# Slot rows and weights of a mixture of experts: a one-hot product per block, or a table written once

### What does this kernel compute?

```python
scores = jax.nn.sigmoid(h @ w_router)
...                                             # four of eight groups of experts are kept
_, e_idx = lax.top_k(masked, 6)
w_sel = jnp.take_along_axis(scores, e_idx, axis=-1)
w_sel = w_sel / jnp.sum(w_sel, axis=-1, keepdims=True) * 2.5
...
tok_buf = jnp.zeros((n_rows,), jnp.int32).at[dest].set(tok_flat[order])     # the slots
w_buf = jnp.zeros((n_rows,), jnp.float32).at[dest].set(w_flat[order])
...
def expert_block(args):
    tok, wt, e = args
    xb = h[tok]
    yb = swiglu(xb, w1[e], w3[e], w2[e])        # (silu(xb @ w1) * (xb @ w3)) @ w2
    return yb * wt[:, None]
...
return jnp.zeros_like(h).at[tok_buf].add(ys)
```

### Which lines change?

A table in DRAM, `tab_d`, holds a row number and a weight for every slot of up to 116 blocks. GpSimd first fills it with defaults. VectorE picks, for each token and each of its six experts, the weight (`r_entry_weights`, in portion 3) and the place in the table (`r_entry_places`, in portion 4), and GpSimd writes the 6,144 entries with 48 indexed DMAs of 128 entries, between the gathers and scatters of the first blocks (`enter`, `TURNS`). At the end of block 4's turn the table is read back to SBUF as `tab`. Blocks 0 to 6 get their slots as before; from block 7 on row numbers come from `tab`, copied by GpSimd, and the weights from `tab` from block 5's turn on, in which `hidden` of block 4 is computed.

```diff
@@ -1255,8 +1265,9 @@
                         hidden_turn(b)
                     reached(pe, s_xg[b], 16 * mine)
                     rows_in(b)
-                    reached(pe, s_slot, i + 2)
-                    find_slots(i + 2, b)
+                    if isinstance(i, int):
+                        pe.wait_ge(s_slot, i + 2)
+                        find_slots(i + 2, b)
                     if not first:
                         reached(pe, s_ehe, i - 1)
                         reached(pe, s_ey, i - 2)
@@ -1595,6 +1606,7 @@
                 step(ts(rsm[:, WS, NT:2 * NT], rsm[:, WS, NT:2 * NT], ROUTED_SCALE, None, ALU.mult))
                 step(tt(rs1[:], rs1[:], bc(rsm[:, WS, NT:2 * NT].unsqueeze(2), [P, NT, NE]), ALU.mult))
+                r_entry_weights()
                 step(v.tensor_copy(wparts[:, :, 0, :], rs1[:]))
                 step(tt(rs1[:], rs1[:], wparts[:, :, 0, :], ALU.subtract))
                 step(v.tensor_copy(wparts[:, :, 1, :], rs1[:]))
@@ -1633,6 +1645,28 @@
                 step(v.tensor_copy(ends[:], rsm[0:1, PE_, :]))
                 ts(eblk_i[:], eblk[:, 0:1], float(NE - 1), None, ALU.min).then_inc(s_tab, 1)
+            def picked(of, out):
+
+                for h in range(2):
+                    t4 = slice(4 * h, 4 * h + 4)
+                    shape = [P, NT // 2, NE, TOP_K]
+                    step(tt(eqv[:], eq6[:, t4], bc(of[:, t4].unsqueeze(3), shape), ALU.mult))
+                    step(v.tensor_reduce(out[:, t4], eqv[:].rearrange("c i e k -> c i k e"), AX.X, ALU.add))
+
+            def r_entry_weights():
+                dve.wait_ge(s_rc, 3)
+                picked(rs1, ent_w[:, :, :, 1])
+
+            def r_entry_places():
+
+                a_, b_ = pos6[:, 0], pos6[:, 1]
+                picked(dest, a_.rearrange("c (i k) -> c i k", k=TOP_K))
+                step(ts(b_, a_, 1.0 / P, -(P - 1.0) / (2 * P), ALU.mult, ALU.add))
+                step(ts(b_, b_, ROUND, None, ALU.add))
+                step(ts(b_, b_, ROUND, None, ALU.subtract))
+                step(ts(a_, a_, float(TB), None, ALU.mult))
+                v.scalar_tensor_tensor(place[:], b_, 1.0 - P * TB, a_, ALU.mult, ALU.add).then_inc(s_ent, 1)
+
             def onehot(i, b):
                 e = dve.value_load(blk_row[0:1, bass.ds(i, 1)], min_val=0, max_val=NE - 1)
@@ -1676,7 +1710,7 @@
                 slots(1, 1)
             portions = {0: [r_groups], 1: [r_group_choice, r_top], 2: [r_select, r_selected],
-                        3: [r_ranks, r_weights], 4: [r_blocks], 6: [first_slots], 7: [second_slots]}
+                        3: [r_ranks, r_weights], 4: [r_blocks, r_entry_places], 6: [first_slots], 7: [second_slots]}
             for i in range(NT + 1):
                 if i:
                     b = (i - 1) % 2
@@ -1723,36 +1757,35 @@
             n_blocks = dve.value_load(nblk[0:1, 0:1], min_val=NE, max_val=MAX_BLOCKS)
             n_less_2 = dve.value_load(nblk[0:1, 1:2], min_val=NE - 2, max_val=MAX_BLOCKS - 2)
-            def hidden(b):
-                v.scalar_tensor_tensor(hid[b][:], sil[b][:], held_w[b][:, 0:1], ps[:, b, FE:2 * FE],
+            def hidden(i, b):
+                w = held_w[b][:, 0:1] if isinstance(i, int) else \
+                    tab_w.rearrange("p t w -> p (t w)")[:, bass.ds(2 * i + 1, 1)]
+                v.scalar_tensor_tensor(hid[b][:], sil[b][:], w, ps[:, b, FE:2 * FE],
                                        ALU.mult, ALU.mult).then_inc(s_eh, 1)
-
-            def pick_rows(i, b):
-                v.tensor_copy(row_id[b][:], ids[:, bass.ds(i, 1)]).then_inc(s_rid, 1)
             def pair(j):
                 for i, b, stored in ((2 * j + 1, 1, j - 1), (2 * j + 2, 0, j)):
                     reached(dve, s_esl, i)
-                    hidden(1 - b)
+                    early = isinstance(i, int)
+                    if not early:
+                        dve.wait_ge(s_tabd, 16 * (2 + NT * TOP_K))
+                    hidden(i - 1, 1 - b)
                     turned_low(i, b)
-                    reached(dve, s_slot, i + 2)
-                    hold(i, b)
-                    slots(i + 2, b)
-                    if not (isinstance(i, int) and i == 1):
-                        reached(dve, s_sc[b], 16 * stored)
-                        pick_rows(i - 2, b)
-                    onehot(i + 3, 1 - b)
+                    if early:
+                        dve.wait_ge(s_slot, i + 2)
+                        hold(i, b)
+                        slots(i + 2, b)
+                        if i + 3 <= 6:
+                            onehot(i + 3, 1 - b)
                     new_expert(dve, i + 1, weights_low)
             pairs(dve, n_blocks, pair)
             last = (n_blocks // 2) * 2
             dve.wait_ge(s_esl, last + 1)
-            hidden(0)
+            hidden(last, 0)
             dve.wait_ge(s_sc[1], 16 * (n_less_2 // 2))
-            pick_rows(last - 1, 1)
             dve.wait_ge(s_sc[0], 16 * (n_blocks // 2))
-            pick_rows(last, 0)
             dve.wait_ge(s_fbc, 32)
             for i in range(NT):
@@ -1869,6 +1902,13 @@
             step.run(p.affine_select(out=lowg[:], in_=lowg[:], compare_op=ALU.is_gt, fill=0.0, base=0,
                                      pattern=[[1, NGRP], [-1, NGRP]], channel_multiplier=0))
             step.settle()
+            step.run(p.iota(ent[:, :, :, 0], [[1, NT], [0, TOP_K]], base=0, channel_multiplier=NT,
+                            allow_small_or_imprecise_dtypes=True))
+            step.run(p.iota(tab[:, :, 0], [[0, TB]], base=SEQ, channel_multiplier=1,
+                            allow_small_or_imprecise_dtypes=True))
+            step.run(p.memset(tab_w[:, :, 1], 0.0))
+            step.settle()
+            p.dma_start(tab_d.rearrange("(p t) w -> p t w", t=TB), tab[:]).then_inc(s_tabd, 16)
             p.memset(pwt[:, 0, 0:1], 0.0).then_inc(s_rc, 3)
@@ -1878,20 +1918,32 @@
                                      bounds_check=SEQ - 1, oob_is_err=False)\
                  .then_inc(s_xg[b], 16)
-            def scatter(b):
-                p.indirect_dma_start(out=ffn_d[b], out_offset=bass.IndirectOffsetOnAxis(ap=row_id[b][:, 0:1], axis=0),
+            def scatter(b, rows):
+                p.indirect_dma_start(out=ffn_d[b], out_offset=bass.IndirectOffsetOnAxis(ap=rows, axis=0),
                                      in_=yo[b][:], in_offset=None, compute_op=ALU.add).then_inc(s_sc[b], 16)
             gp.wait_ge(s_h2st[0], 16 * 4)
             gp.wait_ge(s_h2st[1], 16 * 4)
             gp.wait_ge(s_zst, 16 * (NT + 2))
-            gp.wait_ge(s_tab, 1)
+            def enter(n0, n1):
+
+                gp.wait_ge(s_tabd, 16 * (1 + n0))
+                for n in range(n0, n1):
+                    i, k = n // TOP_K, n % TOP_K
+                    p.indirect_dma_start(out=tab_d, in_=ent[:, i, k, :], in_offset=None,
+                                         out_offset=bass.IndirectOffsetOnAxis(ap=place[:, n:n + 1], axis=0))\
+                     .then_inc(s_tabd, 16)
+
+            gp.wait_ge(s_ent, 1)
             for b in range(2):
                 step(p.memset(xg[b][:], 0.0))
+            enter(0, 6)
             gp.wait_ge(s_slot, 1)
             gather(0)
+            enter(6, 14)
             gp.wait_ge(s_slot, 2)
             gather(1)
+            enter(14, 18)
             gp.wait_ge(s_slot, 3)
             gp.wait_ge(s_xgt, 1)
             gather(0)
@@ -1899,41 +1951,55 @@
             gp.wait_ge(s_syst[1], 16 * 4)
             n_blocks = gp.value_load(nblk[0:1, 0:1], min_val=NE, max_val=MAX_BLOCKS)
+            def row_of_table(i, o):
+                p.tensor_copy(o[:], tab[:].rearrange("p t w -> p (t w)")[:, bass.ds(2 * i, 1)]).then_inc(s_tick, 1)
+
             def settled(n):
                 reached(gp, s_tick, n)
                 tt(pwt[:, 2, 0:1], pwt[:, 3, 0:1], pwt[:, 3, 0:1], ALU.mult).then_inc(s_tick, 1)
             def pair(j):
-                for i, b, ticks in ((2 * j + 1, 1, 4 * j - 1), (2 * j + 2, 0, 4 * j + 1)):
-                    first = isinstance(i, int) and i == 1
-                    reached(gp, s_slot, i + 3)
+                for i, b, ticks in ((2 * j + 1, 1, 8 * j), (2 * j + 2, 0, 8 * j + 4)):
+                    if isinstance(i, int):
+                        gp.wait_ge(s_slot, i + 3)
+                        gp.wait_ge(s_xgt, i + 1)
+                        gather(b)
+                        if i > 1:
+                            gp.wait_ge(s_ey, i - 1)
+                            scatter(b, ids[:, i - 2:i - 1])
+                        enter(*TURNS[i - 1])
+                        continue
                     reached(gp, s_xgt, i + 1)
-                    settled(0 if first else ticks)
+                    row_of_table(i + 2, slot_id[b])
+                    settled(ticks + 1)
                     gather(b)
-                    if first:
-                        continue
                     reached(gp, s_ey, i - 1)
-                    reached(gp, s_rid, i - 1)
```

(42 more changed lines are left out.)

### What did one profiled run look like?

How to read it: one execution, slowest core, us unless ns; L and a number is a source line. 1 busy time by engine, 2 the same in 40 slices (tenths; PEclk the granted TensorE clock), 3 DMA queues, 4 the chain that set the end, 5 groups by cost and what they waited for, 6 DMA issues and landing times.

```text
span 1587.8 us, 24910 instructions
## 1 busy us (share of the span) xinstructions
PE 1470.7 (93%) x5963; PEld 923.0 (58%) x5964; DVE 956.1 (60%) x1897; ACT 594.9 (37%) x887; POOL 424.1 (27%) x496
## 2 busy tenths in 40 slices
PE   5898999999999999899999999999999999999930
PEld 3465444445444444577777777777777777777610
DVE  5364466510243264777787787677667777688739
ACT  5101001021311211555565565455445555566512
POOL 0891000000000000133333333333333334334410
PEclk9898999999999999899999999999999999999965
DMA  8531333310430341789899899889878789899763
GB/s 305 162 91 65 120 120 118 135 40 0 161 124 40 134 184 63 282 289 359 266 340 362 273 371 323 259 279 307 291 238 301 248 307 339 270 360 365 250 204 153
DMA packets 115429, 353.11 MB, mean 222 GB/s; under 512 B 22905, under 2 KB 59706, under 8 KB 90178
## 3 DMA queue, kind: packets, MB, share of 16 engines
q1 hardware_dynamic: 89482, 279.30, 46.0%
q0 software_dynamic: 24192, 68.71, 19.2%
q10 hardware_dynamic: 1720, 4.67, 0.8%
HBM read 310.21 MB, written 61.36 MB: 234 GB/s over the span
## 4 chain that ended last, share of the span: by engine, by line
PE 86%; DVE 6%; DMA 3%; issue 2%; ACT 1%; SPq 1%; ACTq 0%; DVEq 0%; POOLq 0%; POOL 0%
PE ps L1233 18%; PE ps L1005 15%; PE ps L1219 9%; PE ps L1217 9%; PE ps L1218 9%; PE ps L1082 6%; PE ps L1205 5%; PE ps L1161 3%; PE ps L964 2%; PE ps L921 2%; PE ps L1182 1%; PE ps L1224 1%; PE ps L1142 1%; DMA w2t<-in_w 1%; PE ps L1132 1%
## 5 line engine op out<-in xcount | busy, mean ns | idle before, releaser
L1713 DVE TENSOR_TENSOR w_parts<-w_raw,w_parts (+1 forms) x256 | 296.5, 1220 | 47.0 <-ACT w_parts L810 39.0
L1233 PE MATMUL ps<-w2t,hidT 128*128 x664 | 307.9, 607 | 4.7 <-ACT hidT L852 4.7
L1217 PE MATMUL ps<-w_parts,xgh 128*128 (+1 forms) x664 | 294.6, 444 | 5.9 <-DVE xgl L1704 5.9
L810 ACT ACTIVATE w_parts<-w_raw (+1 forms) x256 | 249.7, 1046 | 57.0 <-issue 36.1
L1219 PE MATMUL ps<-w_parts,xgl 128*128 (+1 forms) x664 | 262.2, 395 | 0.0
L1218 PE MATMUL ps<-w_parts,xgh 128*128 (+1 forms) x664 | 259.9, 391 | 0.0
L1005 PE MATMUL ps<-hT,win 128*128 128x512 f32 x576 | 251.4, 593 | 1.5 <-ACT U L699 0.8
L1233 PEld LDWEIGHTS ps<-w2t,hidT 128*128 128x128 f32 x664 | 120.3, 191 | 125.9 <-issue 125.9
L1905 POOL TENSOR_TENSOR pwt<-pwt 128x1 f32<-128x1 f32 x165 | 58.7, 356 | 477.8 <-DVE slot_id L1656 335.3
L1005 PEld LDWEIGHTS ps<-hT,win 128*128 128x128 f32 x576 | 107.9, 190 | 132.2 <-issue 131.0
L1882 POOL DMA_INDIRECT ffn_d<-yo,row_id x83 | 176.1, 2122 | 20.7 <-issue 20.4
(11 more groups left out here) (323 smaller groups left out, 1501.1 us busy)
## 6 DMA issues: line engine op xcount, KB each, us to landing
w_raw<-in_w SPq DMA_DIRECT2D x128, 1024.0 KB, 10.1
w2t<-in_w SPq DMA_DIRECT2D x64, 1024.0 KB, 11.7
wada<-in_w_ada SPq DMA_DIRECT2D x16, 1024.0 KB, 5.4
win<-in_w_in SPq DMA_DIRECT2D x18, 512.0 KB, 6.4
ada<-in_w_ada SPq DMA_DIRECT2D x4, 2048.0 KB, 17.1
ffn_d<-zrow SPq DMA_DIRECT2D x10, 512.0 KB, 5.0
ffn<-ffn_d SPq DMA_DIRECT2D x10, 512.0 KB, 9.1
x_tok<-in_x SPq DMA_DIRECT2D x8, 512.0 KB, 6.5
```

The lines of the kernel that those rows point to most:

```text
L810: a.activation(w_parts[:, bass.ds(high_of(e) + n * (W13 // 4), W13 // 4)], raw[:, bass.ds(low_of(e) - W_LO + n * (W13 // 4), W13 // 4)], A ...
L1217: t.matmul(ps[:, b, :], xgh[b][:, k, :], high[:, :, k, :], start=(k == 0), stop=False)
L1233: mm = t.matmul(ps[:, bank + n, :], hidT[b][:, k, :], w[:, bass.ds(third(e) * FK + k, 1), n * 512:(n + 1) * 512], start=(k == 0), stop=(k ...
L1713: tt(w_parts[:, bass.ds(low, W13 // 4)], raw[:, bass.ds(low - W_LO, W13 // 4)], w_parts[:, bass.ds(high_of(e) + n * (W13 // 4), W13 // 4)] ...
```

### How fast was the old version?

| | |
|---|---|
| time, median of 3 runs | 1588.2 us (1586.25 to 1589.53) |
| time of the profiled execution; its span | 1589.55 us; 1587.8 us |
| busy: PE, DVE, ACT, POOL | 1470.7 us (93%), 956.1 (60%), 594.9 (37%), 424.1 (27%) |
| 600 to 640 us: PE busy; granted clock; DMA share | 37.37 us of 40; 1.00; 0.18 |
| 640 to 680 us | 33.32 us of 40; 0.87; 0.83 |
| 800 to 1000 us | 200.00 us of 200; 1.00; 0.97 |
| 1000 to 1200 us | 200.00 us of 200; 1.00; 0.83 |
| 1200 to 1400 us | 200.00 us of 200; 1.00; 0.91 |
| 1400 to 1510 us | 106.77 us of 110; 1.00; 0.93 |

### What was expected?

TensorE was taken as the bound in the expert loop. The terms summed as 1588.2 - 16.4 + 14 + 12 + 3 = 1600.8 us; prediction 1601 us, range 1587 to 1615.

### What happened to the run time?

Run time went up by 2.3%.

The changed kernel takes 1623.46 us (median of 4 runs, 1622.51 to 1624.14), the kernel before 1587.22 us beside it: a ratio of 1.0227 (95% interval 1.0210 to 1.0245), 36 us slower. The profiled spans are 1622.3 and 1587.8 us, 34.5 us apart.

The account below looks back on a forecast made before the run.

Parts of the forecast that it names:

- The table: GpSimd's 30 writes in four turns bring the table back near 720 us, TensorE wants block 5's rows near 709: plus 12 us.
- The selections: Two `picked` calls on VectorE, about 14.4 us, stand before `hidT` copies and stall TensorE 6.4 and 7.7 us: plus 14 us.
- The slot products: Eight products on TensorE, 0.21 us a block, dropped from 78 blocks of the expert loop: minus 16.4 us.
- DMA may keep a little of the gain: DMA, 0.91 to 0.97 busy in most of the expert loop, may hold back some gain; no size given.
- The clock: TensorE's granted clock falls after the pauses from selections and table: plus 3 us.
- The way to the other side: Slot products cost TensorE their whole 0.34 us, 26.5 in all, and the table arrives in time: 1575.7 us; faster given 0.13.

Follow-up runs that it names:

- three variants: The changed kernel with the table used from block 11 (1613.93 us), with selection products stored experts innermost (1622.76 us), or with the table used from block 19 (1600.59 us).

### Why was the prediction wrong?

The prediction was 1601 us with a range of 1587 to 1615; the kernel takes 1623.5. Its direction was right, but each of the larger terms was mis-sized, and all to the same side. The main cause of the slower time is that TensorE stands in three pauses that the making of the table brings: two behind VectorE's selections, which alone cost about 19 us, and one behind GpSimd's writes, which costs 22.7, against a net 9.8 us that the dropped slot products give back. Between the two profiled spans that reads: block 5's gathered rows are turned 21.7 us later (721.98 against 700.32; 19.7 of it with the selections alone), the step from block 5 to block 6 takes 32.99 us instead of 10.34 (+22.7), the 76 steps to block 82, the last, win 13.2, and the stretch behind them loses 3.4. Together 34.5 us, to rounding.

- **The table, forecast as plus 12 us: the step that failed most.** It cost 22.7 us: TensorE paused 20.2 us before block 5's first product and then worked at a lower clock (0.74 was granted in 720 to 760 us). The prediction counted 30 writes at 1.1 us into turns that already held a gather and a scatter. On the clock of the kernel before it had the last write near 712 us, the table back near 720 and block 5's first product wanted near 709. The writes took 1.36 us each (40.9 us in four turns): 0.96 us and a 0.30 us gap as a rule, up to 1.97 us for some. It left out that before each turn's writes GpSimd waits for the earlier ones to land, here 1.74 us in the third turn. GpSimd's four turns took 62.2 us instead of 41.4. Blocks 2 to 4 ran 21.05 us later than before; less that shift, the last write went out at 718.8 us and `hidden` had the table at 723.8, nearly 4 us later than forecast. The product was also wanted earlier than forecast, as this row of the kernel before shows:

```profile
704.53 0.79 PE L1217 MATMUL ps<-w_parts,xgh 128*128 x1
```

So of the 8 us by which the pause exceeds the forecast, about half is the later table and about half the earlier need. The prediction also saw only the wait for the table. With selections and writes in place but the table never read, the kernel took 1622.1 us, 15.7 above the selections alone, because the gathers behind the writes came late. With three writes a turn and the table first used for block 19 it took 1600.6 us, and TensorE did not wait there at all.

- **The selections, forecast as plus 14 us.** Alone in the kernel before they cost 19.0 us (1606.4). The prediction scaled an operation that writes neighbours: 3.35 us for 3,072 elements, so 1.7 for 1,536. The multiplications took 1.76 us, but the reductions, which read with a stride of six elements, 2.85: 4 x 1.15 = 4.6 us more. With the stride moved to the multiplication's output that one took 2.83 us, the reduction 1.75, and the kernel 1622.8 us: nothing is won so.
- **The slot products, forecast as minus 16.4 us.** They had 0.21 us from start to start, but a block became 0.17 us shorter (10.17 instead of 10.34): the products behind the turned rows start 0.93 us after these in half of the blocks and 0.89 in the others, before 0.89 us plus the 0.21. That gives 13.2 us over 76 blocks. In the two kernels that used the table later a block took 10.15 us, with 0.89 to 0.92 us there; why the change itself has the 0.93 stays open.
- **"DMA may keep a little of the gain"** was said and given no number: 3.4 us. In the last blocks the DMA share is 1.03, as it was before, and ScalarE, which makes the parts of the weights, gets to the `hidT` copy late: TensorE's longest wait there is 4.9 us, 3.2 before. The rest is the lower clock behind that wait: the eight second products took 5.34 us instead of 3.69. From block 82's rows to the end the changed kernel and its three variants, all without the products there, took 93.7 to 94.7 us; the kernel before, and the two variants that kept the products for every block, 90.4 to 91.7.
- **The clock, forecast as plus 3 us.** Behind the first two pauses the shared expert's eight products took 5.16 and 6.54 us instead of 3.60 and 3.70, and behind the third block 5's first product lasted 7.95 us instead of 5.90 (746.79 to 754.74; before 704.53 to 710.43). That is 6.5 us, twice the forecast, and it is part of the 19 and the 22.7 above. About 0.9 us came back in block 0, whose first product took 7.20 us instead of 8.12.

The way to the other side, slot products worth their whole 0.34 us and a table in time, did not come about: they were worth half of that, and the table was late.

### What carries over to other kernels?

Work moved out of a loop into its first turns lands on engines that serve the loop there: count those turns in full, with gaps and the waits between batches, against the time of one turn, and look at what stands behind the new work in the same queue (here gathers) as well as at who waits for its result. A one-time preparation on an engine that feeds the bounding one is paid at once, while its return of 0.17 us a block needs the whole loop, and a part of that return goes to the next bound, here the weights' transfers. Spreading the same writes until they fit beside a turn's own work, and using the table only after the last of them, took away the whole pause behind them. Even so that kernel stays 15.2 us slower than the one before: the selections alone cost 19.0 us, more than the dropped products give back.

### What did the runs show of the hardware?

An indexed write of 128 entries of 8 bytes holds GpSimd 0.96 us (median of 48) and a gap of 0.30 us, about as long as the gather of a block's 128 rows of 4 KB each (median 1.07 us): the issue was hardly cheaper for the fewer bytes. The Trainium skill (Perfetto Trace Analysis, DMA Instruction — SWDGE (GPSIMD)) says that the window of such a transfer ends when its descriptors are written, not when the data has moved. The trace agrees: in the kernel whose table is never read, the gather issued at 732.02 us held GpSimd 1.86 us, and its rows were there at 742.07.

In float32 on VectorE, one strided side, a read 24 bytes apart or a write 256 bytes apart, raises 1,536 elements from 1.75 to about 2.85 us. The Trainium skill (Advanced Engine Details and Errata, SBUF Cachelines) has lines of 16 bytes, and a penalty where each access goes to another line; both cases here agree, with 1.1 us of penalty.

TensorE stood for 8.8 and 12.1 us between 600 and 640 us, its granted clock over these 40 us was 0.74 (1.00 before), and the eight products behind the pauses took 5.16 and 6.54 us instead of 3.60 and 3.70: the pause is paid a second time by work that runs in part at the lower of the two clocks, 1.2 instead of 2.4 GHz.
